# Input x with channels on the partitions in the projections, and another block layout and order of work in the mixers

**Profiler page.** How to read it: one execution, slowest core, us unless ns; L and a number is a source line. 1 busy time by engine, 2 the same in 40 slices (tenths; PEclk the granted TensorE clock), 3 DMA queues, 4 the chain that set the end, 5 groups by cost and what they waited for, 6 DMA issues and landing times. The chain is left out here.

```text
span 1122.7 us, 19048 instructions; the slowest of 8 cores (1109.5 to 1122.7 us)
## 1 busy us (share of the span) xinstructions
PE 1003.5 (89%) x7266; PEld 880.2 (78%) x7266; DVE 631.9 (56%) x1361; ACT 527.1 (47%) x1110; POOL 221.0 (20%) x344
## 2 busy tenths in 40 slices
PE   5799999999999999979886698978897979999996
PEld 1397989889898898969675587867687539999995
DVE  0385556565555655336187677674566464555554
ACT  0545344343444434164253689878741343444442
POOL 0020202102020120202231480778432000000000
PEclk9898999999999999999897699989899889999998
DMA  9844362525336142455386244211152904455430
GB/s 279 268 130 122 114 185 64 186 62 175 118 119 207 53 175 84 171 179 201 134 253 189 72 133 123 88 57 58 41 178 65 289 29 151 169 184 209 171 131 38
DMA packets 57963, 158.58 MB, mean 141 GB/s; under 512 B 6769, under 2 KB 34193, under 8 KB 51218
## 3 DMA queue, kind: packets, MB, share of 16 engines
q1 hardware_dynamic: 57874, 157.38, 43.1%
HBM read 126.01 MB, written 31.34 MB: 140 GB/s over the span
## 5 line engine op out<-in xcount | busy, mean ns | idle before, releaser
L471 PE MATMUL acc<-h_hi,first_r 128*128 128x256 f32 x640 | 120.9, 289 | 3.6 <-DVE h_lo_r L757 3.6
L478 PE MATMUL acc<-w_hi_r,h_hi 128*128 128x512 f32 (+1 forms) x320 | 115.6, 361 | 0.0
L478 PE MATMUL acc<-w_hi_r,h_lo_r 128*128 128x512 f32 (+1 forms) x320 | 113.7, 355 | 0.0
L478 PE MATMUL acc<-w_lo_r,h_hi 128*128 128x512 f32 (+1 forms) x320 | 113.3, 354 | 0.0
L969 POOL TENSOR_TENSOR sq<-ytmp 128x512 f32<-128x512 f32 x20 | 23.3, 1163 | 425.2 <-ACT ytmp L629 425.2
L471 PEld LDWEIGHTS acc<-h_hi,first_r 128*128 128x128 f32 x640 | 103.3, 197 | 4.0 <-DVE h_lo_r L757 4.0
L2617 PE MATMUL ga<-h_hi,gu_hi 128*128 128x256 f32 x352 | 100.2, 285 | 4.0 <-DVE h_lo_r L2759 4.0
L2617 PE MATMUL ga<-h_lo_r,gu_hi 128*128 128x256 f32 x352 | 100.2, 285 | 0.0
L2617 PE MATMUL ga<-h_hi,first_r 128*128 128x256 f32 x352 | 100.0, 284 | 0.0
L629 ACT ACTIVATE ytmp<-ytmp 128x512 f32<-128x512 f32 x38 | 24.0, 632 | 158.0 <-DVE ytmp L830 158.0
L471 PE MATMUL acc<-h_lo_r,first_r 128*128 128x256 f32 x320 | 92.1, 288 | 0.0
(11 more groups left out here) (334 smaller groups left out, 2475.3 us busy)
## 6 DMA issues: line engine op xcount, KB each, us to landing
records<-recb SPq DMA_DIRECT2D x9, 2832.0 KB, 11.2
first<-w_gate_up SPq DMA_DIRECT2D x22, 1024.0 KB, 6.1
mod_w<-w_mod_rest SPq DMA_DIRECT2D x128, 128.0 KB, 2.3
rin<-records SPq DMA_DIRECT2D x22, 512.0 KB, 4.0
wd<-w_down SPq DMA_DIRECT2D x22, 512.0 KB, 3.9
w_lo<-w_piece SPq DMA_DIRECT2D x4, 2048.0 KB, 15.2
xt<-x_chain SPq DMA_DIRECT2D x7, 1024.0 KB, 6.6
first<-records SPq DMA_DIRECT2D x22, 256.0 KB, 4.6
```

The lines of the kernel that those rows point to most:

```text
L471: mm = pe.matmul(a[:, c * BT:(c + 1) * BT], w[:, k, at], h[:, k, :], start=k == 0 and n == 0, stop=k == KD - 1 and n == 2)
L478: mm = pe.matmul(a[:, 0:GROUP_COLS[g]], h[:, k, tok], w[:, k, :], start=k == 0 and n == 0, stop=k == KD - 1 and n == 2)
```

**Timings so far.**

- time, median of 3 runs: 1126.91 us (1119.36 to 1132.71)
- the profiled execution: 1124.5 us, its slowest core's span 1122.7 us
- spans of the cores: 1109.5 to 1122.7 us, granted clock 0.950 to 0.958
- busy in the whole span: PE 1003.5 us (89%), DVE 631.9 (56%), ACT 527.1 (47%), POOL 221.0 (20%)
- 0 to 60 us: PE 40.25 us; DMA share 0.92 in the first 32 us, 0.84 in the next 28
- 114 to 330 us (projections): PE 209.88 us of 216, DVE 125.07, ACT 81.54, POOL 29.26
- 600 to 700 us (mixers): PE 76.49 us of 100, DVE 72.40, ACT 74.36, POOL 42.63
- 700 to 760 us (mixers): PE 51.19 us of 60, DVE 40.92, ACT 48.13, POOL 44.79
- 1000 to 1122 us (SwiGLU): PE 111.98 us of 122

**Computes.**

```python
D_MODEL, SEQ, CTX_LEN = 1024, 2048, 256      # one layer, batch 1
def rmsnorm(x, w):
    y = x * lax.rsqrt(jnp.mean(x * x, axis=-1, keepdims=True) + EPS) * w
...
h_x = modulate(rmsnorm(x, attn_norm), sh1, sc1)       # h * (1 + scale) + shift
h_c = modulate(rmsnorm(ctx, attn_norm), csh1, csc1)
p = h @ w_in                                          # 3632 columns
...
# gated delta rule, chunks of 64, 4 heads of 128, two directions
lower = jnp.where(strict, jnp.einsum('bhnid,bhnjd->bhnij', kb, k) * decay, 0.0)
system = lower + jnp.eye(c)
sol = lax.linalg.triangular_solve(system, rhs, left_side=True, lower=True)
...
x = x + g1 * (mix_x @ w_out)
x = x + g2 * swiglu(modulate(rmsnorm(x, ffn_norm), sh2, sc2), w_gate, w_up, w_down)
return rmsnorm(x, final_norm)
```

**Change tried.** x and the context reach the chip transposed (channels on the partitions). The 16 transposes of a block and their evacuations are gone. The squares are taken for the whole tile by ScalarE, added over the channel groups on GpSimd (for the first block on VectorE), split into two parts, and two matmuls with a matrix of ones sum them over the partitions; ScalarE makes the root for all 256 columns, VectorE scales one half of x and GpSimd the other, and gain and shift are applied from SBUF. In the first block's loading x goes ahead of the fourth piece of the modulation weights. In the mixers the tiles of the 32x32 blocks have their number outermost, so that packs and spreads move runs of 32 elements where they moved single elements at a stride of 32, and the three transposes take strided views instead; the packs of direction 0 in the first group go from GpSimd to ScalarE, and the lists of TensorE, ScalarE and VectorE have new orders (an excerpt stands at the end).

```diff
-    next_h = [] if b == OWN else ["H0", "H1", "H2", "H3"]
+    next_h = [] if b == OWN else ["R"]
...
-TURN_SEQ = [(-1, f"H{g}") for g in range(4)] + [(b, n) for b in range(NBLK) for n in turns(b)]
-TURN_BY_ACT = ("H0", "H2", "VT0", "KT1")
+TURN_SEQ = [(-1, "R")] + [(b, n) for b in range(NBLK) for n in turns(b)]
+TURN_BY_ACT = ("R", "VT0", "KT1")
...
-        xt = sb("xt", [P, TB, D])
+        xt = sb("xt", [P, KD, BT])
 
         ext_t = h_raw[:, 1 - OWN % 2, :, :].rearrange("p k n -> p (k n)").rearrange("p (t n) -> p t n", t=TB)
-        ext_tok = xt
+        ext_tok = xt[:, :, :].rearrange("p k n -> p (k n)").rearrange("p (t n) -> p t n", t=TB)
...
+        def sum_channels(eng, b):
+
+            x = h_raw[:, b % 2, :, :]
+            eng.wait_ge(squared, b + 1)
+            for n, half in enumerate((4, 2, 1)):
+                if n:
+                    eng.wait_ge(ss_step, 5 * b + n)
+                eng.tensor_tensor(x[:, 0:half, :], x[:, 0:half, :], x[:, half:2 * half, :], ALU.add).then_inc(ss_step, 1)
+            eng.wait_ge(ss_step, 5 * b + 3)
+            eng.tensor_copy(h_hi[:, b % 2, 0, :], x[:, 0, :]).then_inc(ss_step, 1)
+            eng.wait_ge(ss_step, 5 * b + 4)
+            eng.tensor_tensor(h_lo[:, b % 2, 0, :], x[:, 0, :], h_hi[:, b % 2, 0, :], ALU.subtract).then_inc(ss_step, 1)
+
+        rstd = lambda b: h_raw[:, b % 2, KD - 1, :]
+
+        def h_formed(eng, b, half=1):
+
+            eng.wait_ge(h_act, 2 * b + half + 1)
+            eng.wait_ge(h_dve, 2 * b + half + 1)
...
-                if g == 3:
+                if g == 2:
...
-            def turn_h(b, g):
-
-                pe.wait_ge(xs_done, b + 2)
-                turn_free(b, f"H{g}")
-                for j in range(4):
-                    k, i = 2 * g + j // 2, j % 2
-                    mm = pe.transpose(turn_bank(b, f"H{g}")[:, j * P:(j + 1) * P], xt[:, i, k * P:(k + 1) * P], ident)
-                mm.then_inc(turn_full, 1)
+            def sum_squares(b):
+
+                pe.wait_ge(ones_done, 1)
+                pe.wait_ge(ss_step, 5 * (b + 1))
+                turn_free(b - 1, "R")
+                bank = turn_bank(b - 1, "R")[:, 0:BT]
+                pe.matmul(bank, ones_r[:, :], h_hi[:, b % 2, 0, :], start=True, stop=False)
+                pe.matmul(bank, ones_r[:, :], h_lo[:, b % 2, 0, :], start=False, stop=True).then_inc(turn_full, 1)
...
-            turn_h(-1, 0)
-            turn_h(-1, 1)
+            def mod_rows_of(g):
+                pe.wait_ge(wmod_in[g], 16)
+                for k in range(KD):
+                    mm = pe.matmul(PA[g][0:2, :], silu_c[:, :, k], wst[g][:, k, :], start=k == 0, stop=k == KD - 1)
+                mm.then_inc(row_full, 1)
+
+            pe.wait_ge(silu_v, 3)
+            for g in range(3):
+                mod_rows_of(g)
+            sum_squares(0)
+            mod_rows_of(3)
+            pe.wait_ge(tab_in, 16)
             pe.wait_ge(row_out, 4)
             for c in range(2 * KD):
                 mm = pe.transpose(PL[0][:, 2 * c:2 * c + 2], mod_rows[:, c * P:(c + 1) * P], ident[0:2, 0:2])
             mm.then_inc(mod_full, 1)
-            turn_h(-1, 2)
-            turn_h(-1, 3)
             for b in range(NBLK):
                 pe.wait_ge(h_done, 2 * (b + 1))
                 job(b, "K0")
                 job(b, "K1")
+                job(b, "V0")
+                job(b, "V1")
                 if b < OWN:
-                    turn_h(b, 0)
-                    turn_h(b, 1)
-                job(b, "V0")
-                if b < OWN:
-                    turn_h(b, 2)
-                    turn_h(b, 3)
-                job(b, "V1")
+                    sum_squares(b + 1)
                 job(b, "S0")
                 job(b, "S1")
...
-            def stats(b):
+            def square(b):
 
                 act.wait_ge(x_in, 16 * (b + 1))
-
                 if b >= 2:
                     act.wait_ge(job_full, full(b - 2, jobs(b - 2)[-1]))
-                junk = h_raw[:, b % 2, :, :].rearrange("p (t k) n -> p t (k n)", t=TB)
-                for i in range(TB):
-                    act.activation(junk[:, i, :], xt[:, i, :], ACT.Square, accum_out=ss[:, i:i + 1]).then_inc(ss_done, 1)
-                act.wait_ge(ss_done, 2 * (b + 1))
-                wait(act, xs_done, b)
-                act.activation(rstd[:, :], ss[:, :], ACT.Ln, scale=1.0 / D, bias=eps[:, :]).then_inc(rstd_ln, 1)
-                act.wait_ge(rstd_ln, b + 1)
-                act.activation(rstd[:, :], rstd[:, :], ACT.Exp, scale=-0.5).then_inc(rstd_done, 1)
-
-            def evac_h(b, g):
-                act.wait_ge(turn_full, turn_no(b - 1, f"H{g}"))
-                for j in range(2):
-                    k, s = 2 * g + j, 1 if b == 0 else 0
-                    ins = act.activation(h_raw[:, b % 2, k, :], turn_bank(b - 1, f"H{g}")[:, j * BT:(j + 1) * BT], ACT.Identity,
-                                         scale=gain[:, s, k:k + 1], bias=mod[:, k, s:s + 1])
-                ins.then_inc(turn_act, 1)
+                act.activation(h_raw[:, b % 2, :, :], xt[:, :, :], ACT.Square).then_inc(squared, 1)
+
+            def root(b):
+
+                act.wait_ge(turn_full, turn_no(b - 1, "R"))
+                act.activation(rstd(b), turn_bank(b - 1, "R")[:, 0:BT], ACT.Ln, scale=1.0 / D, bias=eps[:, :]).then_inc(turn_act, 1)
+                turn_gone(act, b - 1, "R")
+                act.activation(rstd(b), rstd(b), ACT.Exp, scale=-0.5).then_inc(rstd_done, 1)
+
+            def form_h(b, g):
+                act.wait_ge(xs_back if g >= 2 else xs_front, b + 1)
+                for k in (2 * g, 2 * g + 1):
+                    s = 1 if b == 0 else 0
+                    ins = act.activation(h_raw[:, b % 2, k, :], xt[:, k, :], ACT.Identity, scale=gain[:, s, k:k + 1], bias=mod[:, k, s:s + 1])
+                ins.then_inc(h_act, 1)
...
-                    stats(b + 1)
-                silu(b, "K0")
+                    square(b + 1)
                 if b == 0:
                     split_w(2)
                 silu(b, "K1")
-                if b < OWN:
-                    evac_h(b + 1, 0)
                 if b == 0:
                     split_w(3)
                 silu(b, "V0")
+                silu(b, "V1")
+                ln_exp()
                 if b < OWN:
-                    evac_h(b + 1, 2)
-                silu(b, "V1")
-                if b < OWN:
-                    split_h(b + 1)
-                ln_exp()
+                    root(b + 1)
...
+                if b < OWN:
+                    form_h(b + 1, 0)
                 norm(b, "K0")
+                if b < OWN:
+                    form_h(b + 1, 2)
                 norm(b, "K1")
+                if b < OWN:
+                    split_h(b + 1)
...
             def scale_x(b):
                 dve.wait_ge(rstd_done, b + 1)
-                for i in range(TB):
-                    ins = dve.tensor_scalar(xt[:, i, :], xt[:, i, :], rstd[:, i:i + 1], None, ALU.mult)
-                ins.then_inc(xs_done, 1)
-
-            def evac_h(b, g):
-                dve.wait_ge(turn_full, turn_no(b - 1, f"H{g}"))
-                for j in range(2):
-                    k, s = 2 * g + j, 1 if b == 0 else 0
-                    ins = dve.tensor_scalar(h_raw[:, b % 2, k, :], turn_bank(b - 1, f"H{g}")[:, j * BT:(j + 1) * BT], gain[:, s, k:k + 1],
-                                            mod[:, k, s:s + 1], ALU.mult, ALU.add)
-                ins.then_inc(turn_dve, 1)
+                dve.tensor_tensor(xt[:, 0:4, :], xt[:, 0:4, :], rows(rstd(b), 4), ALU.mult).then_inc(xs_front, 1)
+
+            def form_h(b, g):
+                dve.wait_ge(xs_front, b + 1)
+                dve.wait_ge(xs_back, b + 1)
+                for k in (2 * g, 2 * g + 1):
+                    s = 1 if b == 0 else 0
+                    ins = dve.tensor_scalar(h_raw[:, b % 2, k, :], xt[:, k, :], gain[:, s, k:k + 1], mod[:, k, s:s + 1], ALU.mult, ALU.add)
+                ins.then_inc(h_dve, 1)
 
             def rest_h(b):
 
...
+            def scale_x(b):
+
+                pool.wait_ge(rstd_done, b + 1)
+                pool.tensor_tensor(xt[:, 4:8, :], xt[:, 4:8, :], rows(rstd(b), 4), ALU.mult).then_inc(xs_back, 1)
...
+            scale_x(0)
+            for b in range(NBLK):
+                squares(b, "K0")
+                if b < OWN:
+                    sum_channels(pool, b + 1)
+                squares(b, "K1")
+                if b < OWN:
+                    scale_x(b + 1)
...
-                ins = copy(blocks_in[r, :, u:u + HA], src[r, :, SUB * b:SUB * b + SUB].rearrange("p h c -> p c h"))
-            ins.then_inc(packed, 1)
+                ins = copy(blocks_in[r, u:u + HA, :], src[r, :, SUB * b:SUB * b + SUB])
+            ins.then_inc(packed[d], 1)
...
-                by_head = lambda x, b: x[blk32(b), :, u:u + HA].rearrange("p c h -> p h c")
+                by_head = lambda x, b: x[blk32(b), u:u + HA, :]
...
-                dve.wait_ge(packed, 2 * (GROUPS[g][-1] + 1))
```

(204 more changed lines are left out.)

523 lines of the change are left out of this document (253 added, 270 removed).

**Estimate beforehand.** The prediction took TensorE to set the projections' time and hand-offs to bind the mixers. Savings of 12 (transposes), 4 (start) and 7 us (mixers) summed to 23 us, giving 1104 us, between 1086 and 1123 us.

**After the run.** New time over old: 0.987, so faster.

The changed kernel took 1107.76 us (median of 4 runs, 1106.39 to 1111.38) against 1123.13 us for the kernel before, which had one more run beside it: ratio 0.987, 95% interval 0.983 to 0.991. That is 15.4 us or 1.3% faster, inside the range of the forecast and 7.6 us less gain than its sum. The executions before the change lie further apart (1119.14 to 1132.71 us) than those after it.

The account below looks back on a forecast made before the run.

Parts of the forecast that it names:

- the range of the forecast: Whole kernel: between 1086 and 1123 us; faster by over 1% 0.78, within 1% 0.15, slower 0.07.
- its sum: Whole kernel: savings of 12 us (transposes), 4 us (start) and 7 us (mixers) make 23 us, giving 1104 us.
- The transposes: Projections: transposes of x gone, less two matmuls of 256 columns, saves 1.5 us for each of eight blocks, 12 us.
- The way to the other side that the forecast feared most: Keys or h 2 us late in eight blocks and new mixer orders costing 12 us by packs delaying ScalarE: 1139 us.
- The step that failed: Projections: work moved among ScalarE, VectorE and GpSimd hides behind TensorE, provided the next block's h is ready in time.
- The start: Before the first projection product: without transposes and with x loaded earlier, 4 us less.
- The mixers: Mixers, bound by hand-offs: with shorter spreads, slower turns and new orders, 7 us less.
- faster spreads: Mixers: spreads at 300 ns instead of 422; some 160 save ScalarE 19 us, partly reaching the end.
- three more packs on it: Mixers: the three added packs take 4 us of the 19 us that spreads save on ScalarE.
- slower turns on VectorE: Mixers: three strided turns for each of four groups cost VectorE some 5 us more, partly on the chain.
- a gain of the new orders: Mixers: new orders counted within the 7 us less, with no size of their own given.
- The final stages: Stages at the end of the kernel: they don't change.

**Why the forecast held in its direction and its range, and where its sum was off.**

**The main cause.** The time fell by 15.4 us (1123.13 to 1107.76 us) because TensorE no longer transposes x in each block of the projections and because it waits less in the mixers. By the means of the eight cores, in one profiled execution of each kernel, the projections are 7.3 us shorter (485.3 to 478.0 us), the mixers 8.1 us (323.5 to 315.4 us), the start 1.1 us. In the mixers TensorE idles 11.3 us less (63.3 to 52.0 us), and its products take 3.0 us more (260.3 to 263.3 us), because more of them ran at the lower level of the clock, 1.2 GHz (42.4 us in place of 36.0). The transposition of x is now part of how the host prepares the inputs and lies outside the measured time.

**The transposes.** The forecast put the transposes of x, less the two matmuls that now sum the squares, at 1.5 us for each of eight blocks, 12 us together. The size was right: the shortest blocks went from 47.5 to 46.0 us, and with the mixers of before put back a steady block still took 46.0 us. The mean of the six intervals in the middle fell by 1.9 us, because before some of them also waited longer for the copy of the keys (0.39 to 1.36 us on core 5); after the change each waits 0.39 us. The way to the other side that the forecast feared most, keys or h coming late in eight blocks, did not happen in any of these.

**The step that failed: the moved work doesn't hide in the first block.** The forecast said that the work moved among the other engines hides behind TensorE's, with the busy times from 114 to 330 us as its reason. The first block lies before that stretch, and VectorE also forms the low parts of the weights there. Its timeline in the changed kernel, core 5:

```profile
84.61 0.20 DVE L900 COPY small<-acc 128x48 f32<-128x48 f32 x1
86.64 1.23 DVE L756 TENSOR_TENSOR xt<-xt,h_lo 128x1024 f32<-128x1024 f32 x1 [1.83 <-ACT h_lo L589]
87.78 0.20 DVE L900 COPY small<-acc 128x48 f32<-128x48 f32 x1
...
97.71 2.35 DVE L771 TENSOR_TENSOR h_lo_r<-h_lo,h_hi 128x1024 fp32r<-128x1024 f32 x2
...
100.83 0.68 DVE L928 COPY recb<-turn 128x512 f32<-128x512 f32 x1
```

The scaling of x stands between the two narrow copies (those of the gates' columns), waits 1.83 us for ScalarE's root, and TensorE waits 3.68 us for the second copy; 2.54 us more it waits where the low part of h stands ahead of the copy of the keys. The stretch from the first product to the second block's narrow columns became 2.9 us longer (86.9 to 89.8 us), where two blocks without transposes should have made it 3 us shorter. TensorE idled 4.3 us more in it and was at 1.2 GHz for 14.6 us in place of 10.4.

Moving those two pieces of VectorE's work back in the first block alone took this stretch to 85.9 us, and the projections from 478.0 to 474.6 us (85.8 and 474.4 us when it was run again). What came back is the scaling's part: its wait fell to 0.64 us, and TensorE was at 1.2 GHz for 11.0 us. Moving the low part of h gave back no idle time: in place of 2.54 us TensorE waited 2.17 us for ScalarE and 0.88 us for VectorE. So about 4 of the 5.9 us that the first stretch fell short are shown, and 1.9 are left. The other stretches: the middle blocks gained 2.6 us more than forecast (11.6 where six blocks at 1.5 us make 9), and the last block took 1.5 us more, in which TensorE idled 0.3 us longer and was at 1.2 GHz for 5.1 us in place of 3.0; no run tried its cause. Together that is the 4.7 us by which the projections fell short of 12.

**The start was mis-sized.** The forecast gave 4 us, and 1.1 were measured. It read the wait for the second half of the transposes (4.23 us) as what the start is waiting for. In both kernels VectorE forms the low part of the first weights until about 46.5 us and only then makes the gain, without which h can't be formed. VectorE before, core 5:

```profile
44.35 2.29 DVE L786 TENSOR_TENSOR first_r<-first,first_r 128x2048 fp32r<-128x2048 f32 x1 [1.93 <-ACT first_r L607]
...
46.78 0.24 DVE L792 SCALAR_TENSOR_TENSOR gain<-mod,col 128x8 f32<-128x8 f32 x2
```

and after:

```profile
44.18 2.29 DVE L799 TENSOR_TENSOR first_r<-first,first_r 128x2048 fp32r<-128x2048 f32 x1 [2.60 <-ACT first_r L619]
...
46.61 0.24 DVE L809 SCALAR_TENSOR_TENSOR gain<-mod,col 128x8 f32<-128x8 f32 x2
```

Work on h begins at 46.89 us after and at 47.06 us before. Without transposes h follows a little faster, and TensorE waits 8.75 us in one piece where it waited 4.23 and 3.60. This is read from the timelines; no run changed the start alone.

**The mixers: near in size, by luck in part.** The forecast gave 7 us, and 8.1 were measured. It added up single items: time off ScalarE by faster spreads, three more packs on it, slower turns on VectorE, and a gain of the new orders for which it had no row. The single durations were sized well: 307 ns for a spread where 300 were estimated, and 5.8 us more for the turns of four groups (4 x (0.71 + 0.70 + 0.04) us) where 5 were. The packs were not: the forecast charged ScalarE 4 us for the added ones and left out that the others get faster too, and ScalarE's packs took 15.9 us for 52 copies after, 17.0 us for 40 before. Above all the parts do not add up, so that the sum came near is luck in part. Behind the changed projections the mixers take, by the layout of the 32x32 blocks and by the lists of calls (the order of work on TensorE, ScalarE and VectorE):

| | old block layout | new block layout |
|---|---|---|
| old lists | 325.9 us | 320.8 us |
| new lists (with three packs more on ScalarE) | 331.7 us | 315.4 us |

The layout gives 5.1 us with the old lists and 16.3 us with the new; the new lists cost 5.8 us on the old layout and give 5.4 us on the new. Each is one profiled execution, and the same mixers differ by up to 2.4 us from one to another; the gap of 11 us between the two gains of the layout is well beyond that. The orders and the place of the three packs were changed together, so their shares stay open.

TensorE's waits show part of the reason. With the new lists its longest wait in the mixers, for the system of a step, is 4.9 us on either layout; with the old lists it is 11.9 to 13.8 us. But with the new lists and strided spreads TensorE waits 11.8 us for these and 6.1 us for the corner copies, with runs of 32 elements 2.9 and 3.0 us. In the sum it idled 63.2 us with new lists on the old layout, 2.4 us less than with both old. The stage became longer all the same, because its products took 8.2 us more (260.3 to 268.5 us), 52.4 us of them at 1.2 GHz in place of 36.2. That the way in which the waits are spread over the stage brings the lower clock fits this; it was not tested by itself. In the changed kernel, core 5 (total us, times, longest us):

```profile
PE bank_k L1294 <- DVE sring L2118: 5.4, 2, 4.9
...
PE bank_i L1383 <- ACT corner L1755: 3.0, 4, 1.8
PE bank_i L1353 <- ACT low L1755: 2.9, 4, 1.7
```

and in the kernel before:

```profile
PE bank_k L1258 <- DVE sring L2074: 13.0, 2, 12.3
PE bank_i L1317 <- ACT low L1716: 10.4, 11, 1.8
```

**The final stages** did not change, as forecast (output stage 53.9 and 53.7 us, SwiGLU 187.6 and 187.5 us).

**What to carry to other kernels.**

Work that hides behind TensorE in a steady block need not hide in the first one, where one-time work (weights, masks) sits on the same engines; read the first block's waits by themselves, give it its own order if need be, and look after each move whether the wait is gone or has gone to the next release. A hand-written order of calls is worth what the durations under it are: the same lists cost 5.8 us on the old layout and gave 5.4 us on the new, so a layout and an order have to be timed together, and in all four pairings. Waits are not the whole price: count also how much of the work ran at the lower clock. A serial start is shortened only at what ends last (here, by the timelines, the low part of the first weights ahead of the gain), which need not be the longest idle time in the middle.

**What the runs showed of the hardware that was not expected.**

**A third level of the granted clock.** Beside 1.00 (2.4 GHz) and 0.5 (1.2 GHz) the records show 0.81 for about 150 us. In four profiles it began on most cores at about 97 us, gave way to 0.5 for some us, and lasted from about 108 to 258 us (to 275 us on two cores), ending with TensorE as busy as before (138.61 of 140 us). Ahead of it TensorE had idled 3.68 us, and 2.32 us more within its first part, and it had been at the lower level for part of the time (a mean of 0.60 from 100 to 110 us); but in the first timing of the same kernel the same stretch had 0.66, and 1.00 followed. In a fifth profile two cores had 0.81 from 862 to 1023 us. A block took 51.8 us in place of 46.0, and the step from one matmul of 256 columns to the next 0.133 us in place of 0.120. On one chip the changed kernel, with the drop on six cores of its profile, took 1123.7 us, and the one with the first block in the old order, without it, 1102.7 us; how much of the 21 us is the drop, and whether the order keeps it away, is not shown. The Trainium skill, TensorE: Matmul & The Clock Gate, section "Seeing it yourself", describes a peak-current limit that takes a whole die to 13/16 of the clock once three cores run dense matmuls. The level agrees (0.81), but not the extent: cores 0 and 1 had it while cores 2 and 3 of the same die did not, all eight cores kept 1.00 through the same stretch in the first timing, and where it came it ended under full load.

**A GpSimd operation took four times as long beside one of VectorE.** GpSimd's subtraction on 512 elements, 1.30 us elsewhere, took 5.35 us in the first block, while VectorE's subtraction on 4096 elements ran (core 5):

```profile
76.28 4.83 DVE L777 TENSOR_TENSOR w_lo_r<-w_lo,w_hi_r 128x4096 fp32r<-128x4096 f32 x1
```

```profile
76.91 5.35 POOL L1000 TENSOR_TENSOR sq_r<-sq,sq_hi 128x512 fp32r<-128x512 f32 x1
```

It ended 1.15 us after VectorE's. The Trainium skill, SBUF — State Buffer, section "SBUF: two separate sides", says that a VectorE operation with two SBUF inputs and a GpSimd operation that reads SBUF share a port that one of them holds for its whole instruction. The trace agrees: VectorE's operation had started 0.63 us earlier, and GpSimd's ended 1.15 us behind it, about its usual duration. No run took the two apart. TensorE did not wait for the squares of the keys there.

**At a stride of 128 bytes ScalarE's copies take over a third longer.** Spreads of 128 elements for each of 32 partitions took 422 ns at that stride and 307 ns in runs of 32, and the packs 423 and 306 ns. The Trainium skill, SBUF — State Buffer, section "Door 1: The DMA port swizzle", speaks of lines of 16 bytes, where each access that crosses to a new line pays; the trace agrees in direction.
